# Half-size products, seven for eight, in the second matrix of a feed-forward block

### What does this kernel compute?

```python
def conv_ffn(h, w_up, conv_w, conv_b, w_down):
    u = causal_dwconv(h @ w_up, conv_w, conv_b)
    g, val = jnp.split(u, 2, axis=-1)
    return (jax.nn.silu(g) * val) @ w_down
...
h = rmsnorm(x, ffn_norm_w)                 # x: 1024 tokens x 1024 features
x = x + conv_ffn(h, w_up, ..., w_down)
return rmsnorm(x, final_norm_w)            # w_down: 2816 x 1024
```

### Which lines change?

Blocks 0 to 15 of the 22 are taken as two groups of eight (first index of d), and the tokens as two halves (second index); two output tiles make a pair, and a11, a12 (tile 2p+1) and a21, a22 (tile 2p) are their weights for the two groups. With S1 = a21 + a22, S2 = S1 - a11, S3 = a11 - a21, S4 = a12 - S2 and T1 = d12 - d11, T2 = d22 - T1, T3 = d22 - d12, T4 = d21 - T2, seven products of eight matmuls serve the four quarters of the pair. The other six blocks (R) are four products of six matmuls. GpSimd makes the S (128x1024 each) for each pair; VectorE makes the T (128x4096 each) once, T1 and half of T2 within the last pair of the first matrix. VectorE adds the products to x in pieces of 128x512. Weights come in three parts for a tile, 512, 512 and 384 KB, into places whose former contents set when each load starts. The squares of the last norm wait for the last pair's sums of weights and its product S2·T2.

```diff
+        def eighth(v):
+            return v.rearrange("p (k m) -> p k m", k=DOWN_H)
+
+        DOWN_IN = (ACTV[:, 0:DOWN_H, 0:512], ACTV[:, 0:DOWN_H, 512:LAT],
+                   ACTV[:, DOWN_H:2 * DOWN_H, 0:512], ACTV[:, DOWN_H:2 * DOWN_H, 512:LAT])
+        DOWN_T1, DOWN_T2, DOWN_T4 = HG[:, :, 0:512], HG[:, :, 512:LAT], area(0, DOWN_H, 512)
+        DOWN_T3 = DOWN_IN[1]
+        DOWN_A = [[eighth(XFLAT[:, 4096 + 1024 * i:4096 + 1024 * (i + 1)]) for i in range(4)],
+                  [eighth(area(34816 + 1024 * i, 1024)) for i in range(4)]]
+        DOWN_S1, DOWN_S2, DOWN_S4 = eighth(area(39936, 1024)), eighth(area(38912, 1024)), eighth(XC[:, 0:1024])
+        DOWN_R = [v.rearrange("p (k m) -> p k m", k=DOWN_K - 2 * DOWN_H)
+                  for v in (area(40960, (DOWN_K - 2 * DOWN_H) * P), XC[:, 1024:1024 + (DOWN_K - 2 * DOWN_H) * P])]
...
+        def down_banks(q):
+
+            return [5, 6, 7, 3, 4] if (q - PAIR0["down"]) % 2 else [0, 1, 2, 3, 4]
...
+            def down_load(p, second, part):
+
+                first_k, n = ((0, DOWN_H), (DOWN_H, DOWN_H), (2 * DOWN_H, DOWN_K - 2 * DOWN_H))[part]
+                dst = DOWN_R[second] if part == 2 else DOWN_A[p > 0][2 * second + part]
+                src = wdown[2 * p + 1 - second][:, first_k * P:(first_k + n) * P].rearrange("p (k m) -> p k m", k=n)
+                sp.dma_start(dst, src).then_inc(down_in[2 if part == 2 else second], 16)
+
+            def residual_back(k):
+                sp.dma_start(XL[:, k:k + 2, :], x_store[:, k:k + 2, :]).then_inc(x_in[k // 2], 16)
+
+            up_end, d0 = PAIR0["up"] + UP_PAIRS, PAIR0["down"]
+            sp.wait_ge(u_u2, up_end)
+            for second in range(2):
+                for part in range(2):
+                    down_load(0, second, part)
+            sp.wait_ge(u_u3, up_end)
+            sp.wait_ge(x_saved, 16 * KT)
+            for k in (0, 2):
+                residual_back(k)
+            sp.wait_ge(u_c12, up_end)
+            sp.wait_ge(w_sums, 4 * up_end)
+            for second in range(2):
+                if second:
+                    sp.wait_ge(fc_ready, UP_T)
+                down_load(0, second, 2)
+            for p in range(1, KT // 2):
+                q = d0 + p
+                if p == 1:
+                    sp.wait_ge(fm_ready, UP_T // 2)
+                    sp.wait_ge(down_in[0], 32)
                 else:
-                    wd = WD[m % 2 if m > 1 else 1]
-                if m == 1:
-                    sp.wait_ge(w_sums, 4 * (PAIR0["up"] + UP_PAIRS))
-                if m == 2:
-                    sp.wait_ge(fm_ready, UP_T // 2)
-                    sp.wait_ge(u_u3, PAIR0["up"] + UP_PAIRS)
-                if m >= 3:
-                    sp.wait_ge(ps_ready, TINDEX[("down", "res", m - 2)] + 1)
-                sp.dma_start(wd, wdown[m].rearrange("p (k m) -> p k m", k=DOWN_K)).then_inc(down_in[m % 2 if m else 2], 16)
-                if m in (2, 3):
-                    sp.wait_ge(u_u3, PAIR0["up"] + UP_PAIRS)
-                    if m == 2:
-                        sp.wait_ge(x_saved, 16 * KT)
-                    if m == 3:
-                        sp.wait_ge(ps_ready, TINDEX[("down", "res", 0)] + 1)
-                    for k in (2 * m - 4, 2 * m - 2) if m == 2 else (4, 6):
-                        sp.dma_start(XL[:, k:k + 2, :], x_store[:, k:k + 2, :]).then_inc(x_in[k // 2], 16)
+                    sp.wait_ge(u_c11, q)
+                    sp.wait_ge(w_sums, 4 * q)
+                for part in range(2):
+                    down_load(p, 0, part)
+                if p == 1:
+                    sp.wait_ge(down_in[1], 32)
+                else:
+                    sp.wait_ge(u_u3, q)
+                for part in range(2):
+                    down_load(p, 1, part)
+                if p == 1:
+                    sp.wait_ge(u_u3, q)
+                    sp.wait_ge(w_sums, 4 * q)
+                    for k in (4, 6):
+                        residual_back(k)
+                sp.wait_ge(u_c12, q)
+                for second in range(2):
+                    down_load(p, second, 2)
...
+            for p in range(KT // 2):
+                q = PAIR0["down"] + p
+                a11, a12, a21, a22 = DOWN_A[p > 0]
+                pool.wait_ge(down_in[1], 32 * (p + 1))
+                if p == 0:
+                    pool.wait_ge(fc_ready, UP_T - 2)
+                else:
+                    pool.wait_ge(u_u2, q)
+                pool.tensor_tensor(DOWN_S1, a21, a22, ALU.add).then_inc(w_sums, 1)
+                pool.wait_ge(down_in[0], 32 * (p + 1))
+                pool.wait_ge(w_sums, 4 * q + 1)
+                pool.tensor_tensor(a21, a11, a21, ALU.subtract).then_inc(w_sums, 1)
+                if p == 0:
+                    pool.wait_ge(fc_ready, UP_T)
+                pool.tensor_tensor(DOWN_S2, DOWN_S1, a11, ALU.subtract).then_inc(w_sums, 1)
+                pool.wait_ge(w_sums, 4 * q + 3)
+                if p:
+                    pool.wait_ge(u_c12, q)
+                pool.tensor_tensor(DOWN_S4, a12, DOWN_S2, ALU.subtract).then_inc(w_sums, 1)
...
-            for m in range(KT):
-                t, o = tile("down", "res", m)
-                wd = WD_FIRST if m == 0 else WD[m % 2]
-                pe.wait_ge(down_in[m % 2 if m else 2], 16 * max((m + 1) // 2, 1))
-                wait_slot(t)
-                if m < 2:
-                    pe.wait_ge(c12_read, PAIR0["up"] + UP_PAIRS - 1 + m)
-                    pe.wait_ge(c2_read, 2 * (PAIR0["up"] + UP_PAIRS - 1 + m))
-                for k in range(DOWN_K):
-                    if m == 0:
-                        pe.wait_ge(fm_ready, k + 1)
-                    for c, n in lat:
-                        mm = pe.matmul(ps[:, o + c:o + c + n], wd[:, k, :], ACTV[:, k, c:c + n],
-                                       start=(k == 0), stop=(k == DOWN_K - 1))
-                mm.then_inc(ps_ready, 1)
+
+            def down_product(bank, weights, tokens, start, stop):
+
+                n = weights.shape[1]
+                for k in range(n):
+                    mm = pe.matmul(ps[:, bank * BANK:(bank + 1) * BANK], weights[:, k, :], tokens[:, k, :],
+                                   start=(start and k == 0), stop=(stop and k == n - 1), skip_group_check=True)
+                return mm
+
+            d11, d12, d21, d22 = DOWN_IN
+            rest = [ACTV[:, 2 * DOWN_H:, c:c + 512] for c in (0, 512)]
+            h_done = SUMS0["down"]
+            pe.wait_ge(fm_ready, 2 * DOWN_H)
+            for p in range(KT // 2):
+                q = PAIR0["down"] + p
+                b = down_banks(q)
+                a11, a12, s3, a22 = DOWN_A[p > 0]
+                pe.wait_ge(down_in[0], 32 * (p + 1))
+                pe.wait_ge(c11_read, q - 1)
+                pe.wait_ge(c2_read, 2 * (q - 1))
+                if p < 2:
+                    pe.wait_ge(c12_read, q - 1)
+                down_product(b[1], a12, d21, True, False)
+                pe.wait_ge(u_copied, 3 * (q - 1))
+                down_product(b[0], a11, d11, True, True).then_inc(u_c11, 1)
+                pe.wait_ge(w_sums, 4 * q + 1)
+                if p == 0:
+                    pe.wait_ge(h_sums, h_done + 1)
+                else:
+                    pe.wait_ge(c12_read, q)
+                down_product(b[3], DOWN_S1, DOWN_T1, True, True)
+                pe.wait_ge(w_sums, 4 * q + 3)
+                pe.wait_ge(u_copied, 3 * q + 1)
+                if p == 0:
+                    pe.wait_ge(h_sums, h_done + 3)
+                down_product(b[0], DOWN_S2, DOWN_T2, False, True).then_inc(u_u2, 1)
+                pe.wait_ge(down_in[2], 32 * (p + 1))
+                if p == 0:
+                    pe.wait_ge(fm_ready, DOWN_K)
+                down_product(b[1], DOWN_R[0], rest[0], False, True)
+                if p == 0:
+                    pe.wait_ge(h_sums, h_done + 4)
+                down_product(b[2], a22, DOWN_T4, True, False)
+                down_product(b[2], DOWN_R[1], rest[0], False, True)
+                if p == 0:
+                    pe.wait_ge(u_copied, 3 * q)
+                else:
+                    pe.wait_ge(x_added, 2 * RES_PAIRS + 2 * p)
+                down_product(b[4], DOWN_R[1], rest[1], True, True)
+                pe.wait_ge(u_copied, 3 * q + 2)
+                if p == 0:
+                    pe.wait_ge(h_sums, h_done + 5)
+                down_product(b[0], s3, DOWN_T3, False, True).then_inc(u_u3, 1)
+                pe.wait_ge(c2_read, 2 * q + 1)
+                pe.wait_ge(w_sums, 4 * q + 4)
+                down_product(b[3], DOWN_S4, d22, False, False)
+                down_product(b[3], DOWN_R[0], rest[1], False, True).then_inc(u_c12, 1)
...
+            act.wait_ge(u_u2, PAIR0["down"] + KT // 2)
+            act.wait_ge(w_sums, 4 * (PAIR0["down"] + KT // 2))
...
+                if j == UP_PAIRS - 1:
+                    dve.tensor_tensor(DOWN_T1, d12, d11, ALU.subtract).then_inc(h_sums, 1)
```

(94 more changed lines are left out.)

### What does the profiler show before the change?

One profiled execution on the slowest core, in us unless ns is written; L12 is line 12 of the kernel. 1 busy time (PEld: TensorE's weight loads), 2 busy tenths in 40 slices (PEclk: granted clock), 3 DMA queues, 4 the chain that ended last, 5 costly groups with the idle time before them and its releaser, 6 DMA issues.

```text
span 3117.9 us, 27652 instructions
## 1 busy us (share of the span) xinstructions
PE 2995.2 (96%) x11294; PEld 1527.8 (49%) x11294; DVE 1491.3 (48%) x1868; ACT 766.3 (25%) x937; POOL 618.2 (20%) x410
## 2 busy tenths in 40 slices
PE   7998999998899999999999999999999999999997
PEld 4564445644455444446764455454444444444443
DVE  4645985428755776735754421146444333430001
ACT  3115772124400211124631032122012222210000
POOL 0002874003500222236332001001111222210000
PEclk9999999998899999999999999999999999999998
DMA  6011001110042211114121001000211111121111
GB/s 222 29 32 41 1 1 34 54 36 1 1 178 92 95 40 41 54 42 115 45 86 42 27 27 41 28 27 27 94 41 41 42 53 41 41 76 66 37 37 54
DMA packets 41070, 162.42 MB, mean 52 GB/s; under 512 B 5264, under 2 KB 5776, under 8 KB 36720
## 3 DMA queue, kind: packets, MB, share of 16 engines
q1 hardware_dynamic: 34704, 143.18, 13.2%
q0 software_dynamic: 6240, 17.47, 2.3%
HBM read 148.04 MB, written 15.20 MB: 52 GB/s over the span
## 4 chain that ended last, share of the span: by engine, by line
PE 88%; DVE 8%; ACT 2%; issue 1%; DMA 1%; POOL 0%; SPq 0%; DVEq 0%; ACTq 0%
PE ps L841 32%; PE ps L834 15%; PE ps L1579 10%; PE ps L1454 4%; PE ps L1411 2%; PE ps L1297 2%; PE ps L1152 2%; PE ps L1117 2%; PE ps L1029 2%; PE ps L1044 2%; PE ps L1058 2%; PE ps L937 1%; PE ps L963 1%; DVE arena L2235 1%; PE ps L1442 1%
## 5 line engine op out<-in xcount | busy, mean ns | idle before, releaser
L834 PE MATMUL ps<-arena 128*128 128x512 f32 x1280 | 476.6, 533 | 12.9 <-ACT arena L1631 10.7
L841 PE MATMUL ps<-arena 128*128 128x512 f32 x1096 | 481.2, 593 | 3.2 <-DVE arena L2439 1.6
L834 PEld LDWEIGHTS ps<-arena 128*128 128x128 f32 x1280 | 243.9, 192 | 240.5 <-issue 230.2
L841 PEld LDWEIGHTS ps<-arena 128*128 128x128 f32 x1096 | 207.7, 190 | 265.2 <-issue 261.0
L841 PE MATMUL ps<-x_lat,arena 128*128 128x512 f32 x688 | 303.9, 592 | 0.0
L1579 PE MATMUL ps<-arena 128*128 128x512 f32 x616 | 264.5, 592 | 0.0
L841 PEld LDWEIGHTS ps<-x_lat,arena 128*128 128x128 f32 x688 | 130.7, 190 | 164.5 <-issue 164.5
L1579 PEld LDWEIGHTS ps<-arena 128*128 128x128 f32 x616 | 117.0, 190 | 147.3 <-issue 147.3
L2414 DVE SCALAR_TENSOR_TENSOR x_ctx<-arena,vectors,x_ctx 128x1024 f32<-128x1024 f32 x120 | 169.6, 1413 | 3.5
L1117 PE MATMUL ps<-arena 64*128 64x512 f32 x504 | 151.6, 682 | 20.5 <-DVE x_ctx L2235 7.7
L1614 ACT ACTIVATE arena<-x_lat 128x1024 f32<-128x1024 f32 x40 | 42.0, 1050 | 465.7 <-DVEq L2366 343.3
(11 more groups left out here) (299 smaller groups left out, 4116.1 us busy)
## 6 DMA issues: line engine op xcount, KB each, us to landing
arena<-in_wall SPq DMA_DIRECT2D x188, 512.0 KB, 3.8
arena<-in_wdown SPq DMA_DIRECT2D x7, 1408.0 KB, 5.9
x_lat<-in_xl_in SPq DMA_DIRECT2D x8, 1024.0 KB, 10.3
residual_store<-x_lat SPq DMA_DIRECT2D x8, 1024.0 KB, 6.3
x_lat<-residual_store SPq DMA_DIRECT2D x8, 1024.0 KB, 8.6
x_lat<-expanded_bias POOLq DMA_DIRECT2D x48, 160.0 KB, 3.6
arena<-expanded_bias POOLq DMA_DIRECT2D x32, 160.0 KB, 4.2
out<-x_lat SPq DMA_DIRECT2D x8, 512.0 KB, 3.0
```

Source lines behind the costliest of these rows:

```text
L834: mm = pe.matmul(ps[:, o + c:o + c + n], W[:, ring_of(g) % WSLOTS, k, :], rhs(k, c, n), start=(k == 0), stop=(k == KT - 1))
L841: mm = pe.matmul(ps[:, bank * BANK:(bank + 1) * BANK], weights[:, k, :], tokens[:, k, :], start=(start and k == 0), stop=(k == 3), skip_gr ...
```

### What were the times without the change?

| | |
|---|---|
| median of 3 executions | 3120.05 us (3118.65 to 3125.84) |
| profiled execution, its own time | 3119.67 us |
| its span in the trace | 3117.9 us |
| TensorE busy / mean granted clock | 2995.2 us (96%) / 0.976 |
| VectorE, ScalarE, GpSimd busy | 1491.3, 766.3, 618.2 us |
| chain that ended last, share of TensorE | 88%; of it line 1579: 10% of the span |
| loads of w_down, from issue to landing | 1408 KB, median 5.9 us |
| square of 128x1024 on ScalarE, line 1614 | mean 1.05 us |
| residual pairs back from memory | 1024 KB, median 8.6 us |

### Faster or slower?

Run time went down by 1.0%.

| | before | after |
|---|---|---|
| median | 3120.24 us (4 executions, 3118.65 to 3125.84) | 3090.45 us (4 executions, 3088.21 to 3091.40) |
| profiled execution, span | 3117.9 us | 3086.4 us |
| from the start of the first matrix's last product to the last matmul of the second | 305.85 us | 278.38 us |
| from there to the start of the last scaling | 10.58 us | 6.98 us |
| mean granted clock | 0.976 | 0.976 |

The kernel became 29.8 us faster; the ratio is 0.990, with a 95% interval of 0.9883 to 0.9917. The two traces differ by 31.5 us: 27.47 us in the product with the second matrix, 3.60 us in the last norm, 0.39 us in an earlier start of the first matrix's last product (no cause is shown for it) and 0.04 us behind. The profiled execution after was the fastest of its four, which is the main reason why the traces differ by more than the medians.

The account below looks back on a forecast made before the run. TensorE was taken to bound the kernel, running without a gap in the second matrix; 3120.05 - 27.5 (32 fewer matmuls) - 0.7 (shorter end) = 3091.9 us, with some allowance 3092, range 3087 to 3099.

Parts of the forecast that it names:

- The main cause: Product with the second matrix: 320 matmuls instead of 352, 0.859 us each, so 27.5 us less on the path.
- No new wait: TensorE in the second matrix: no new wait beyond about a microsecond; the 1.41 us gap stays.
- VectorE's additions: Later pairs of the second matrix: some 8 us of additions within the 68.7 us that each pair has.
- VectorE's first sums of activations: Entry to the second matrix: T1 and half of T2, about 7.4 us, fit where VectorE idled 10.79 us.
- The strongest rival: Each pair's four weight sums of 2.5 us exposed by late loads: four times 10 us, near 3132 us; slower 0.03.
- One term at the handover: Entry: the rest of T2 follows the last gate product at 2799.66 and ends near 2802; TensorE wants T2 at 2812.
- The end: After the second matrix: a smaller last addition and a ScalarE square for a square sum, 0.7 us less.
- The step that failed: At the end: addition 0.69 us instead of 1.24, ScalarE square 1.05 us instead of square sum 1.24; 0.7 us less.
- the two terms of the sum: 27.5 us less from 32 fewer matmuls in the second matrix, and 0.7 us less at the end.

### Why was the prediction right, and where it missed?

**The main cause is fewer matmuls, and it was sized rightly.** The forecast was 320 matmuls instead of 352, at the 0.859 us that one took in the stretch before (302.3 us / 352), so 27.5 us. One took 0.858 us after (274.68 us / 320). From the start of the first matrix's last product to the second matrix's last matmul it took 305.85 us before and 278.38 us after, 27.47 us less. With one product of each pair taken twice, so that 352 matmuls were run with all the new sums and loads kept, the second matrix took 302.15 us again, and the kernel 3117.9 us against 3090.5 us.

**No new wait opened, as forecast.** TensorE was busy 274.67 of 274.67 us over the four pairs, at full granted clock. VectorE's additions, forecast at some 8 us for a later pair, took 5.75 us. The prediction had VectorE's first sums of activations (T1 and half of T2) fit into an idle stretch of 10.79 us: they took 7.7 us there, and TensorE's gap ahead of the first matrix's last product stayed 1.41 us. The strongest rival, weight sums of GpSimd that stand exposed in each pair, did not come true: in the second pair's stretch the sums for the next began at 2921.75, as soon as the weights were there, and ended at 2931.3, 2.7 us into the next pair, where TensorE wants the first of them only 13.7 us in. GpSimd's timeline in the kernel after (start, us, engine, line, what, idle before) shows it:

```profile
2921.75 2.35 POOL L865 TENSOR_TENSOR arena<-arena 128x1024 f32<-128x1024 f32 x1 [59.23 <-DMA arena<-in_wdown]
2924.24 2.34 POOL L868 TENSOR_TENSOR arena<-arena 128x1024 f32<-128x1024 f32 x1
2926.54 2.35 POOL L871 TENSOR_TENSOR arena<-arena 128x1024 f32<-128x1024 f32 x1
2928.97 2.36 POOL L875 TENSOR_TENSOR x_ctx<-arena 128x1024 f32<-128x1024 f32 x1
```

**One term at the handover was too small, without effect.** The second half of T2, which VectorE sums behind the last product of activations and gate, was expected to end near 2802 and ended at 2806.7 (the trace after runs 0.4 us ahead of the one before). The prediction priced VectorE's operations as they run alone; beside GpSimd's sums three of them took longer (3.25 us instead of 1.28, 2.33 instead of 1.23, 4.43 instead of 2.29), 5.2 us together. The addition that TensorE also waits for came right behind and ended at 2807.3, and TensorE came to its product with T2 at 2811.8, so 4.5 us were to spare.

**The end was mis-sized: 0.7 us forecast, 3.6 us measured.** The step that failed was "half a tile (0.69 us) is added instead of a whole one (1.24 us), and the square sum of 1.24 us gives way to a ScalarE square of 1.05 us": it counted only VectorE's and ScalarE's part ahead of TensorE, which did shrink, from 2.73 to 1.92 us. What it left out is that the square sum no longer holds back the first half of the norm's sums over partitions. Before, all 32 records (16 short matmuls) ran behind it in 4.65 us; after, 16 ran during the addition and the square, and 1.95 us were left, 122 ns for a record. Of the 2.70 us between, 16 records fewer at that price are 1.95 us, and the rest is the lower mean clock of the 32 before, 0.77. In the kernel before with nothing changed but its square sums, each made ahead of the wait for the next tile, the time from the second matrix's last matmul to the norm's scaling fell from 10.58 to 7.60 us. In the kernel after with the last square sum put back behind the last addition, it rose from 6.98 to 11.65 us, in part because those 32 records then ran at a mean clock of 0.56.

So the forecast time (3092 us) stood 1.5 us above the measured median, which is within what whole times vary by; of the two terms of the sum one was exact and the other a fifth of what it became. That it came so close is in part chance: the two terms as measured in the traces make 31.1 us, 2.9 us more than forecast, while the medians differ by 29.8 us.

### What carries over to other kernels?

Where TensorE has no gap at full clock, a product less is worth its full price, if the sums that replace it fall to engines with idle time and each is ready before TensorE comes to it: count matmuls, then check each sum's ready time against the time of its use, at the first pair above all. When a reduction is split into "what is already there" and "the last piece", look at which wait holds the first part: here a step of 1.24 us in the wrong place held back another 2 us of work that could have run meanwhile.

### What did the runs show of the hardware beyond what was expected?

VectorE and GpSimd held each other up at the handover when both worked from SBUF. VectorE's 128x1022 operation took 3.25 us instead of 1.28 while GpSimd's sum beside it took 3.15 us instead of 2.36; the gate product took 2.33 us instead of 1.23, half of T2 4.43 us instead of 2.29. VectorE's 0.69 us addition with one operand in PSUM, at 2787.61, kept its time beside a GpSimd sum. The stretches look like whole instructions waiting in turn: GpSimd's operation that began at 2789.98 is longer by about what was left of VectorE's at that moment (to 2790.91), and VectorE's next one, begun at 2790.95, ends 1.07 us behind the end of GpSimd's at 2793.13. The Trainium skill, on the page "SBUF — State Buffer" in the section "Who interferes with whom", says that a VectorE instruction with two SBUF inputs contends with a GpSimd instruction that reads SBUF, as an exclusive lock; this trace agrees, with the 3.25 and 3.15 us above. In the kernel before, which has no GpSimd sum there, the 128x1022 operation took 1.28 us; no run here kept the sums and moved them apart.

TensorE's clock fell during the last norm's sums over partitions (128x2 outputs), although the engine's records stand nearly without gaps there: to a mean of 0.77 in the kernel before, behind an idle gap of 2.73 us, and to 0.56 behind a gap of 2.20 us in the kernel after with the last square sum put back behind the last addition. In the kernel after, where 16 of the records run at once behind the last product, the other 16 ran at 1.00, and the clock fell only in the 3.09 us that followed. The very same order, in the kernel after with one product of each pair taken twice, gave 0.64, and 2.86 us instead of 1.95. Windows (stretch, length, busy us and records of TensorE, its weight loads, VectorE, ScalarE and GpSimd, then clock, DMA share and GB/s), two of the kernel after and one of that with a product taken twice:

```profile
3067.93:3069.90 1.97, 1.94 (x16) 1.86 (x16) 0.00 (x0) 1.25 (x1) 0.00 (x0) 1.00 0.00 0
3069.90:3072.99 3.09, 1.88 (x8) 1.48 (x8) 0.71 (x4) 0.21 (x1) 0.00 (x0) 0.71 0.00 0
...
3098.89:3101.78 2.89, 2.86 (x16) 2.77 (x16) 0.00 (x0) 1.24 (x1) 0.00 (x0) 0.64 0.00 0
```

So the point at which it falls from 2.4 to 1.2 GHz shifted between kernels with the same end, and an end of this kind can differ by about 1 us for that alone. The norm ahead of the first matrix, which no edit touched, shows the same: its 32 records took 4.60 to 5.39 us in the five traces, at a mean clock of 0.78 to 0.66, and the 64 records of the first matrix behind it 29.3 to 30.5 us. Whether the idle gap or the short matmuls bring the fall, no run here separates. The Trainium skill, on the page "TensorE: Matmul & The Clock Gate" in the section "Part 1: The HAM clock gate", ties the clock to how busy the engine has been lately; a fall behind the long products, from 1.00 there to the 0.77 and 0.56 above, agrees with it.
